# Hybrid decoder layer on one core: the transposes of the last pair's earlier outputs moved from steps 7 to 14 into steps 6 to 12

## The chip, the core and the metric

One core of one Trainium2 chip runs the whole layer as one program. The metric is the device time of one execution in microseconds. TensorE (PE, with its weight loads as PEld), VectorE (DVE), ScalarE (ACT), GpSimd (POOL) and SyncE (SP, which here only issues transfers) each run an instruction stream of their own, in order, and wait for each other through semaphores.

## What is computed

A decoder layer on 1024 tokens of width 1024 in float32: two kinds of self-attention side by side, cross-attention over 256 memory tokens, an MLP, and a final norm. Cut to what matters here:

```python
h = rmsnorm(x); qa, ka, va, qf, kf, vf, gate = split(h @ w_in)
ya = dilated_attention(qa, ka, va)               # 8 heads of 64, three dilations mixed, causal
yf = forgetting_attention(qf, kf, vf, log_f)     # 8 heads of 64, causal, decaying bias
x = x + concat(ya, yf) @ w_out
x = x + cross_attention(rmsnorm(x), rmsnorm(mem))
x = x + relu(rmsnorm(x) @ w_up)**2 @ w_down
return rmsnorm(x)
```

## The kernel before, in words

The 16 heads are worked off as 8 pairs. A pair has 16 steps (STEPS): a step is one block of 128 queries of one head against its causal keys, 1 to 8 blocks of 128. For the last pair (LAST_PAIR, pair 7) the number of key blocks by step is LAST_BLOCKS = 1, 2, 1, 2, 3, 4, 3, 4, 6, 8, 7, 8, 7, 6, 5, 5 for steps 0 to 15.

Step u consists of: scores QK(u) on PE into one of two PSUM regions psS (L945, L946), the row maximum with the mask added on DVE (L1870), the exponential on ACT into S or S_odd (L1471), transposes T(u) of the probabilities on PE (L1057), the copy pT on ACT (L1501, in two halves from step 8 on, L1499), the product PV(u) on PE into psO (L1127), and on DVE the reciprocal of the row sum (L1901) and the scaled output written into X (L1905). The steps overlap: pair_steps writes one list of events, and the streams of PE, ACT and DVE each walk the same list and take out of it what is theirs. For the last pair one step of the list reads QK(u+1), T(u), a "head" where there is one, the projection's products G, the transposes Y or the early products P, and PV(u). So whatever PE does at Y stands ahead of PV(u), QK(u+2) and T(u+1) in its stream.

ACT takes from T(u) the copy pT(u) and then the exponential of step u+1; from a head or a Y it takes the copy out of PSUM; from PV of steps 1, 4, 7 and 10 (OUT_STEPS) one rounding of a block of w_out (block_hi, L1482). DVE takes from QK(u+1) the maximum of step u+1, from a head or a Y a subtraction, from PV(u) the output of step u, and in OUT_STEPS a subtraction for the block of w_out (L1738).

The earlier pairs fill PE's idle time with the projection of the next pair. The last pair has only the rest of its own projection to do (37 products of 128x512, L934, in steps 0 to 4, OWN_STEPS). The second of its last two heads, the event ("head", 5, 1), falls in step 6: ACT copies khh twice (L1445), DVE makes klb (L1790) and raises tile_out, which says that both banks psG are free.

What the change moves are the events Y. For the output product the attention's output has to be transposed: 8 tiles t of 128 tokens. Columns 0 to 895 (pairs 0 to 6) are finished before the last pair begins; Y(2t) transposes 4 blocks of tile t into psG[0] and Y(2t+1) 3 blocks into psG[1] (L1096, so 7 transposes a tile, 56 in all). ACT copies each bank to act_hi (L1487) and DVE subtracts to act_lo (L1738), which raises y_lo and frees the bank. The waits on PE:

```python
if u == 0:
    pe.wait_ge(o_out, p * 16)
    pe.wait_ge(tile_out, body_tile(p, -1))
if u >= 2:
    pe.wait_ge(y_lo, u - 1)
```

Here u is the number of the half tile, 0 to 15: the first waits for the second head, each from the third on waits until the half two before it, in the same bank, has been split by ACT and DVE. Events P are products of the output projection done early (out_product, L1033): 6 of them (EARLY_PRODUCTS), for tile 0, after the last Y.

On SP, after the blocks 0 to 3 of w_out (L783; block n+1 waits until DVE has split block n), each finished tile t of Y lets the residual x be loaded over X[:, t, 0:896] (L790), then two more blocks of w_out follow. POOL does nothing in this stretch.

After the 16 steps PE transposes the last pair's own outputs, 4 tiles (L1168), does 36 more early products of tiles 0 and 1, transposes the other 4, and goes on with the output projection.

Of the kernel before, what the change touches and what calls it, by code (L numbers as in the profile page):

```python
# [36 lines left out]
TT = T // P  # L37
# [46 lines left out]
def gaps():  # L84


    room = []
    for u in range(STEPS):
        n, n1 = KEY_BLOCKS[u], KEY_BLOCKS[(u + 1) % STEPS]
        first = 1.0 + 0.15 * n  # L90
        room += [first, max(0.2, 2.3 + 0.18 * n1 - 0.07 * n - first)]
    return room


def pair_steps(kind):

    has_next = kind != LAST_PAIR
    every = PRODUCTS * len(PAIR_TILES)
    first, room, total = {FULL: (0, gaps(), every), SHORT: (0, gaps(), SHORT_PRODUCTS),
                          LAST_PAIR: (SHORT_PRODUCTS, [1.0] * 2 * OWN_STEPS + [0.0] * 2 * (STEPS - OWN_STEPS),
                                      every - SHORT_PRODUCTS)}[kind]
    order = []
    done = early = 0  # L110
    complete = second = None
    for u in range(STEPS):
        if u + 1 < STEPS or kind == FULL:
            order.append(("QK", u + 1))
        order.append(("T", u))
        if u in VT_STEPS[kind] and has_next:
            order.append(("VT", VT_STEPS[kind].index(u)))
        if u < 2 and has_next:
            order.append(("last", u))
        if second is not None:  # L120
            order.append(("head", second, 1))
            second = None
        if complete is not None:
            if kind == LAST_PAIR:
                order.append(("head", complete, 0))
                second = complete
            else:
                order.append(("tile", complete))
            complete = None
        for part in range(2):  # L130
            upto = round(total * sum(room[:2 * u + part + 1]) / sum(room))
            while done < upto:
                j, r0 = divmod(first + done, PRODUCTS)
                r1 = min(PRODUCTS, r0 + upto - done)
                order.append(("G", j, r0, r1))
                if r1 == PRODUCTS:
                    complete = j
                done += r1 - r0
            if not has_next:
                if u in Y_STEPS and part == 0:  # L140
                    order += [("Y", 2 * Y_STEPS.index(u) + half) for half in range(2)]
                elif u > Y_STEPS[-1] and part == 0:
                    upto = round(EARLY_PRODUCTS * (u - Y_STEPS[-1]) / (STEPS - 1 - Y_STEPS[-1]))
                    while early < upto:
                        t, r0 = divmod(early, Y_PRODUCTS)
                        r1 = min(Y_PRODUCTS, r0 + upto - early)
                        order.append(("P", t, r0, r1))
                        early += r1 - r0
            if part == 0:
                if u + 1 == STEPS and kind == SHORT:  # L150
                    order.append(("QK", STEPS))
                order.append(("PV", u))
                if u + 2 == STEPS and kind == SHORT:
                    order.append(("head", complete, 0))
                    complete = None
                if u + 1 == STEPS and kind == SHORT:
                    order.append(("head", PAIR_TILES.index((K_, 0)), 1))
    return order
# [21 lines left out]

Y_STEPS = (7, 8, 9, 10, 11, 12, 13, 14)
Y_PRODUCTS = 3 * (PAIRS - 1)
EARLY_PRODUCTS = 6

# [79 lines left out]
def hybrid_layer(nc, x, mem, g_mix, w_in, b_forget, w_out, g_xattn, g_mem, w_xq, w_xk, w_xv, w_xo,  # L266
# [131 lines left out]
    with ExitStack() as ctx:  # L398
# [512 lines left out]
        def _(pe):  # L911
# [132 lines left out]
            def pair_pe(p, par, which):  # L1044
                has_next = which != LAST_PAIR
                steps = pair_steps(which)
                if p == 0:
                    ahead = next(ev for ev in steps if ev[0] == "G")
# [343 lines left out]
        def _(act):  # L1392
# [96 lines left out]
            def pair_act(p, par, which):  # L1489
                has_next = which != LAST_PAIR  # L1490
                for ev in pair_steps(which):
                    kind, u = ev[0], ev[1]
                    if kind == "T":
# [242 lines left out]
        def _(dve):  # L1736
# [152 lines left out]
            def pair_dve(p, par, which, col, next_col):  # L1889
                has_next = which != LAST_PAIR  # L1890
                if not has_next:
                    dve.wait_ge(last_mask_loaded, 16)
                for ev in pair_steps(which):
                    kind, u = ev[0], ev[1]
                    h, qb = step_of(which, u)
# [461 lines left out]
```

## Time and profile before

| | before |
|---|---|
| median of 3 runs | 1614.35 us (1612.99 to 1614.55) |
| the profiled execution: its own time | 1615.15 us |
| the profiled execution: span in the trace | 1613.4 us |
| PE busy | 1569.9 us, 97% |
| DVE busy | 969.9 us, 60% |
| ACT busy | 721.8 us, 45% |
| mean granted TensorE clock | 0.993 |

Times in the trace are microseconds from the start of the span. In a row of the timeline the first number is the start, the second how long the merged instructions took, xN their number, and the bracket the idle time of the engine before them and who ended it. Successive matmuls overlap in the trace, because each record holds the filling and the draining of the array: the pitch of a group is the distance from its start to the start of what PE does next. In a row of stretches the time an engine was busy is followed by its number of instructions, and then come the granted clock of TensorE (1.00 is 2.4 GHz, 0.50 is 1.2 GHz), the DMA share and GB/s.

### The profile page before, as it was taken

How to read it: one execution, taken by the hardware profiler on the slowest of the kernel's cores; microseconds unless marked ns; L12 is line 12 of the kernel's file. 1: busy time of each engine (PE TensorE's matmuls, PEld its weight loads, DVE VectorE, ACT ScalarE, POOL GpSimd, SP SyncE). 2: the span in 40 equal slices, each digit the busy share in tenths (PEclk: the TensorE clock that was granted, in tenths of full speed). 3: DMA queues.
4: the chain of work that ended last, by engine and by line, in shares of the span. 5: the costliest groups of instructions: out<-in, count | busy, mean ns of one | idle time of the engine just before them, and what ended most of it. 6: DMA issues, size and time to landing. Idle time of an engine off the chain costs nothing.

```text
span 1613.4 us, 20975 instructions
## 1 busy us (share of the span) xinstructions
PE 1569.9 (97%) x8168; PEld 1333.4 (83%) x8168; DVE 969.9 (60%) x1583; ACT 721.8 (45%) x1154; POOL 65.1 (4%) x100
## 2 busy tenths in 40 slices
PE   6999999999999999999999998999999989999998
PEld 5888888888888788898888886788888878888886
DVE  6544444444444443663244568888888877576877
ACT  5645555455554651342132355566666631212113
POOL 0000000000000000000000000222222200000000
PEclk9999999999999899999999999999999999999999
DMA  5211110111100133052120041677777799776754
GB/s 189 56 27 29 28 27 16 27 29 29 27 17 26 39 127 109 27 156 78 39 66 1 30 140 48 245 236 237 253 253 253 272 393 360 280 285 227 255 196 157
DMA packets 153948, 213.32 MB, mean 132 GB/s; under 512 B 6480, under 2 KB 91600, under 8 KB 153840
## 3 DMA queue, kind: packets, MB, share of 16 engines
q1 hardware_dynamic: 137984, 153.34, 28.8%
q0 software_dynamic: 15872, 58.73, 9.9%
q8 instruction: 61, 1.00, 0.3%
q14 instruction: 31, 0.25, 0.0%
HBM read 144.80 MB, written 67.76 MB: 132 GB/s over the span
## 4 chain that ended last, share of the span: by engine, by line
PE 86%; DVE 5%; ACT 3%; SPq 2%; DMA 2%; issue 1%; DVEq 0%; ACTq 0%
PE psG L934 14%; PE psS L1383 8%; PE psO L1306 7%; PE psO L1127 7%; PE psG L1306 5%; PE psG L1383 5%; PE psO L1383 4%; PE psS L1306 4%; PE psG L916 4%; PE psG L917 4%; PE psG L918 4%; PE psS L1057 4%; PE psG L1033 3%; PE psS L946 2%; PE psS L945 2%; PE psG L1257 2%
## 5 line engine op out<-in xcount | busy, mean ns | idle before, releaser
L1127 PEld LDWEIGHTS psO<-V,pT 128*128 128x128 f32 x1152 | 147.8, 193 | 16.6 <-ACT pT L1501 6.6
L1501 ACT ACTIVATE pT<-psS 128x128 f32<-128x128 f32 (+7 forms) x128 | 80.1, 625 | 160.7 <-PE psS L1057 160.6
L1127 PE MATMUL psO<-V,pT 128*128 128x64 f32 x1152 | 145.4, 272 | 2.5 <-ACT pT L1501 2.4
L934 PE MATMUL psG<-act_hi,w_lo 128*128 128x512 f32 x344 | 144.1, 419 | 0.0
L934 PE MATMUL psG<-act_hi,w_hi 128*128 128x512 f32 x344 | 142.0, 413 | 0.0
L934 PE MATMUL psG<-act_lo,w_hi 128*128 128x512 f32 x344 | 139.1, 404 | 0.0
L1471 ACT ACTIVATE S<-S,row_max 128x128 f32<-128x128 f32 (+6 forms) x120 | 92.5, 771 | 70.6 <-DVE row_max L1870 70.6
L1870 DVE CUSTOM_DVE_ANT_1 S<-psS,X 128x256 f32<-128x256 f32 (+4 forms) x98 | 80.5, 821 | 59.5 <-PE psS L946 59.2
L1383 PE MATMUL psS<-opB_hi,act_hi 128*128 128x512 f32 x320 | 100.3, 389 | 2.2 <-DMA act_hi<-op_rows 2.2
L1738 DVE TENSOR_TENSOR w_lo<-raw,w_hi 128x1024 fp32r<-128x1024 f32 x61 | 74.5, 1222 | 38.2 <-ACT w_hi L1396 22.8
L1905 DVE TENSOR_SCALAR X<-psO,row_inv 128x64 f32<-128x64 f32 x128 | 36.3, 284 | 92.8 <-PE psO L1127 89.9
L1057 PE MATMUL psS<-ident,S 128*128 128x128 f32 x537 | 80.1, 276 | 1.8 <-ACT S L1471 1.6
L902 POOL DMA_DIRECT2D op_rows<-a_hi x48 | 32.5, 678 | 1121.4 <-ACT a_hi L1717 1059.2
L1482 ACT ACTIVATE w_hi<-raw 128x1024 fp32r<-128x1024 f32 x35 | 36.7, 1055 | 90.9 <-PE psG L918 72.6
L934 PEld LDWEIGHTS psG<-act_lo,w_hi 128*128 128x128 f32 x344 | 65.0, 189 | 9.8
L1383 PEld LDWEIGHTS psS<-opB_hi,act_hi 128*128 128x128 f32 x320 | 60.1, 188 | 15.1 <-DMA act_hi<-op_rows 2.6
L934 PEld LDWEIGHTS psG<-act_hi,w_lo 128*128 128x128 f32 x344 | 65.0, 189 | 8.5
L934 PEld LDWEIGHTS psG<-act_hi,w_hi 128*128 128x128 f32 x344 | 65.3, 190 | 7.8
L1057 PEld LDWEIGHTS psS<-ident,S 128*128 128x128 f32 x537 | 63.3, 142 | 8.1 <-ACT S L1471 3.4
L1699 ACT ACTIVATE asq<-asq 128x512 f32<-128x512 f32 x49 | 31.0, 633 | 84.7 <-DVE asq L2215 84.7
L945 PE MATMUL psS<-khh,qhl 128*128 128x512 f32 (+3 forms) x192 | 66.6, 347 | 0.2 <-DVE V L1824 0.2
L946 PE MATMUL psS<-klb,qb 68*128 68x512 f32 (+3 forms) x192 | 65.4, 352 | 0.0
(331 smaller groups left out, 3980.2 us busy)
## 6 DMA issues: line engine op xcount, KB each, us to landing
act_hi<-op_rows SPq DMA_DIRECT2D x38, 1024.0 KB, 7.6
act_lo<-op_rows SPq DMA_DIRECT2D x18, 1024.0 KB, 7.4
wf<-in_w_up_dram SPq DMA_DIRECT2D x32, 512.0 KB, 5.3
op_rows<-a_hi POOLq DMA_DIRECT2D x16, 1024.0 KB, 6.5
op_rows<-a_lo POOLq DMA_DIRECT2D x16, 1024.0 KB, 7.8
raw<-in_w_in_dram SPq DMA_DIRECT2D x22, 512.0 KB, 4.0
op_rows<-a_hi POOLq DMA_DIRECT2D x16, 512.0 KB, 3.4
op_rows<-a_lo POOLq DMA_DIRECT2D x16, 512.0 KB, 4.3
```

Source lines behind the costliest of these rows:

```text
L916: nc.tensor.matmul(dst, sh, mh, start=(k == 0), stop=False)
L934: mm = nc.tensor.matmul(dst, a, b, start=(r == 0), stop=(r == 23))
L945: nc.tensor.matmul(dst, qhl[par][h][:, rows_q], khh[par][h][:, keys], start=True, stop=False)
L946: mm = nc.tensor.matmul(dst, qb_[par][h][:, rows_q], klb[par][h][:, keys], start=False, stop=True)
L1057: mm = nc.tensor.transpose(psS[u % 2][:, b * P:(b + 1) * P], S_of(which, u)[:, b * P:(b + 1) * P], ident[:])
L1127: mm = nc.tensor.matmul(psO[:, u % 2, 0:HEAD], pT[:, b * P:(b + 1) * P], V[par][:, b, h * HEAD:(h + 1) * HEAD], start=(b == 0), stop=(b == ...
L1306: mm = nc.tensor.matmul(up_bank(q, name), a[:, cs], b[:, k, :], start=(opens and k == 0 and r == 0), stop=(k == 3 and r == 2), skip_group_ ...
L1383: mm = nc.tensor.matmul(part_bank(n, s), a_op[a][:, k, tok], b_op[b][:, k, :], start=(k == 0 and r == 0), stop=(k == 3 and r == 2))
L1471: nc.scalar.activation(S_of(which, u), S_of(which, u), ACT.Exp, bias=row_max[:, u % 2:u % 2 + 1], scale=-1.0, accum_out=row_sum[:, u % 2:u ...
L1501: nc.scalar.activation(pT[:, first:n], psS[u % 2][:, first:n], ACT.Copy).then_inc(pT_done, 1)
L1738: nc.vector.tensor_tensor(dst, src, hi.bitcast(f32), ALU.subtract).then_inc(sem_, 1)
L1870: nc.vector.tensor_tensor_reduce(out=blocks(S_of(which, u)), in0=blocks(psS[u % 2][:, 0:n * P]), in1=rows, scale=-1.0, scalar=3.0e38, op0= ...
```

## The change

Y_STEPS says at which step each of the 8 tiles is transposed. Before, one tile stands at each of the steps 7 to 14. After, three tiles stand at step 6, two at step 7, and one at each of the steps 8, 10 and 12; steps 9, 11, 13 and 14 have none. The list comprehension is rewritten so that one step can hold several tiles. Since the early products are spread over the steps behind the last of Y_STEPS, their six products, all at step 15 before, come two at each of the steps 13, 14 and 15.

```diff
             if not has_next:
                 if u in Y_STEPS and part == 0:
-                    order += [("Y", 2 * Y_STEPS.index(u) + half) for half in range(2)]
+                    order += [("Y", 2 * t + half) for t in range(TT) if Y_STEPS[t] == u for half in range(2)]
                 elif u > Y_STEPS[-1] and part == 0:
                     upto = round(EARLY_PRODUCTS * (u - Y_STEPS[-1]) / (STEPS - 1 - Y_STEPS[-1]))
                     while early < upto:
...
-Y_STEPS = (7, 8, 9, 10, 11, 12, 13, 14)
+Y_STEPS = (6, 6, 6, 7, 7, 8, 10, 12)
 Y_PRODUCTS = 3 * (PAIRS - 1)
 EARLY_PRODUCTS = 6
```

## Rows read from the trace of the kernel before

**Rows 1.** The page, part 4: the chain that ended last, by engine.

```profile
PE 86%; DVE 5%; ACT 3%; SPq 2%; DMA 2%; issue 1%; DVEq 0%; ACTq 0%
```

**Rows 2.** Busy time by stretch; columns PE, PEld, DVE, ACT, POOL, clock, DMA.

```profile
545.00:550.00 5.00, 4.10 (x25) 2.92 (x24) 2.97 (x9) 2.73 (x5) 0.00 (x0) 1.00 0.00 0
...
550.50:551.00 0.50, 0.46 (x3) 0.08 (x1) 0.00 (x0) 0.49 (x2) 0.00 (x0) 0.54 0.97 311
...
564.00:564.50 0.50, 0.50 (x7) 0.50 (x5) 0.00 (x0) 0.50 (x4) 0.00 (x0) 0.80 0.86 324
...
580.00:585.00 5.00, 4.90 (x40) 4.48 (x41) 3.35 (x10) 3.24 (x8) 0.00 (x0) 1.00 0.27 92
```

**Rows 3.** The chain of waits, late steps and last step: start, us, what.

```profile
586.50 0.49 ACT act_hi L1487
...
587.01 0.42 DVE act_lo L1738
...
587.62 0.55 DVE act_lo L1738
...
590.25 0.49 ACT act_hi L1487
...
591.51 1.66 PE psG L1033 x6
```

**Rows 4.** Timeline of steps 6 to 8: start, us, engine, line [idle before].

```profile
550.27 0.69 PE L1057 MATMUL psS<-ident,S 128*128 128x128 f32 x3 [0.36 <-ACT S L1471]
...
551.87 1.54 PE L1127 MATMUL psO<-V,pT 128*128 128x64 f32 x6 [0.91 <-ACT pT L1501]
...
553.17 0.77 PE L945 MATMUL psS<-khh,qhl 128*128 128x512 f32 x1
...
553.96 1.20 ACT L1445 ACTIVATE khh<-psG 64x512 fp32r<-64x512 f32 x2
...
554.60 1.05 PE L1057 MATMUL psS<-ident,S_odd 128*128 128x128 f32 x4
555.26 0.69 DVE L1790 TENSOR_TENSOR klb<-psG,khh 64x512 fp32r<-64x512 f32 x1 [2.17 <-ACT khh L1445]
...
556.10 1.73 PE L1096 MATMUL psG<-ident,X 128*128 128x128 f32 x7 [0.44 <-DVE klb L1790]
556.26 0.95 DVE L1870 CUSTOM_DVE_ANT_0 S<-psS,last_mask 128x768 f32<-128x768 f32 x1
...
557.62 1.80 PE L1127 MATMUL psO<-V,pT 128*128 128x64 f32 x8
...
558.18 0.96 ACT L1487 ACTIVATE act_hi<-psG 128x512 fp32r<-128x512 f32 x2
558.79 1.15 DVE L1738 TENSOR_TENSOR act_lo<-psG,act_hi 128x512 fp32r<-128x512 f32 x2 [1.58 <-ACT act_hi L1487]
...
561.03 1.48 PE L1057 MATMUL psS<-ident,S 128*128 128x128 f32 x6
...
562.31 1.70 PE L1096 MATMUL psG<-ident,X 128*128 128x128 f32 x7
```

**Rows 5.** Timeline of step 10, into 11, and the end of step 15.

```profile
570.51 0.93 PE L1057 MATMUL psS<-ident,S 128*128 128x128 f32 x7
...
571.15 0.60 ACT L1499 ACTIVATE pT<-psS 128x512 f32<-128x512 f32 x1 [1.38 <-PE psS L1057]
...
571.28 0.93 PE L1096 MATMUL psG<-ident,X 128*128 128x128 f32 x7
...
572.04 1.67 PE L1127 MATMUL psO<-V,pT 128*128 128x64 f32 x14
...
573.52 0.48 PE L945 MATMUL psS<-khh,qhl 128*128 128x512 f32 x1
...
574.44 1.04 PE L1057 MATMUL psS<-ident,S_odd 128*128 128x128 f32 x8
...
594.06 0.61 PE L1168 MATMUL psS<-ident,X 128*128 128x128 f32 x4
```

## The prediction, made before the changed kernel was run

> **What bounds the kernel now.** I read the page first, then the stretches, the chain and last the timeline of the last pair. On the page the chain that ended last is PE for 86% of the span [rows 1], so a delay of PE anywhere is a delay of the end unless something waits it out. The stretches [rows 2] show the exception: in the last pair PE, without a projection to fill its gaps, is busy for 4.10 of 5 us before its clock falls to half (1.2 GHz) at about 550.54 (mean 0.54 from 550.5 to 551); it is back at 2.4 GHz at about 564.2 (mean 0.80 from 564 to 564.5). Later PE is busy for 4.90 of 5 us. The chain of waits of the late steps [rows 3] nevertheless names ACT and DVE: per step ACT's copy of a Y tile (0.49 us until the next link) and DVE's two subtractions (0.61 us from start to start, then 0.55), 1.65 us in all, in front of the output and the next maximum. From one such copy to the next are 590.25 - 586.50 = 3.75 us. So two things limit a late step at once: PE's own work, and a chain that passes through the Y tile. The timeline of steps 6 to 8 [rows 4] gives the prices at half clock and the order in which things are ready, that of steps 10 and 11 [rows 5] the prices at full clock.
>
> **Step 6: the wait comes first.** The new first Y stands behind T(6), which ends at 550.27 + 0.69 = 550.96 [rows 4], and it waits for the second head. ACT copies that head at 553.96, behind the exponential of step 7, DVE makes klb from 555.26, and the first Y of before starts at 556.10, held by exactly that klb [rows 4]. Nothing that the change moves stands ahead of that head on ACT or DVE, so the first Y after starts at 556.10 too, but PE now has nothing to do from 550.96 on: PV(6), QK(8) and T(7), which PE did in that time (pitches 1.30, 1.43 and about 1.0 us [rows 4]), are queued behind it.
>
> **Step 6: three tiles through two banks.** At half clock a tile is 1.52 us (557.62 - 556.10 for 7 transposes [rows 4]). A bank is refilled only when ACT and DVE have split it: the third half tile can start after 4 transposes (data at about 557.2), 0.61 us of ACT (558.79 - 558.18 [rows 4]), 0.61 of DVE [rows 3] and about 0.13 to release PE, at 558.6; the fifth by the same round of 2.5 us at 561.15. The sixth ends at 562.65. Then PV(6), QK(8), T(7) end at 566.25, and the first tile of step 7 at 567.8.
>
> **Step 7: the second tile waits for the exponential.** It needs the bank that ACT empties only after the exponential of step 8 (in ACT's stream that stands in T(7), ahead of the Y). QK(8) is done at 565.4, the maximum (0.95 us [rows 4]) at 566.6, the copy pT(7) at 567.15, the exponential (before, from the maximum's end at 557.21 to ACT's next work at 558.18, 0.97 us [rows 4]) at 568.1, the split 1.35 us later: the half tile starts at 569.5, after a gap of 1.7 us. If the clock is back by then, the other half ends at 570.35, and PV(7), QK(9), T(8) take 0.84 + 1.05 + 0.66 us at the full-clock pitches of [rows 5] (PV 0.211 a block, 1.48 over 7; QK 0.131, 0.92 over 7; T 0.11, 0.77 over 7): T(8) ends at 572.9. Before, it made room for the next Y at 562.31 [rows 4]. **Cost up to there: 10.6 us**, for four more tiles done.
>
> **Steps 8 to 15: what comes back.** Before, from 562.31 to the transposes of the last outputs at 594.06 [rows 5] it took 31.75 us. After, PE's own work there is 52 blocks of PV (11.0 us), 38 of QK (5.0), 46 of T (5.1), three tiles at 0.77 (2.3) and six products at 0.28 (1.7; 1.66 for six [rows 3]): 25.1 us. The products moved to steps 13 and 14 cost PE the same; they fill time in which it would wait for the copy pT, and their inputs are split before (the last half tile, of step 12). To this come waits. In a step without Y, PV cannot start until the first copy is done: 571.15 + 0.60 - 570.51 = 1.24 us after T starts [rows 5], where T itself takes 0.88 for 8 blocks, so some 0.4 us in each of steps 9, 11 and 15; the splits of the tiles at 8 and 10 and the work on w_out (it stays at steps 7 and 10) add some 0.4 more. I take 1.6 us: 26.7 in all. Before, the same PE work and four tiles more (28.2) and 0.95 us for the 1.9 us at half clock leave 2.6 us of waits. **Gain: 31.75 - 26.7 = 5.05 us.** Bounds: 6.65 without any wait, 4.05 with the waits of before.
>
> **The clock.** The trace shows one return, 8.1 us after PE's last gap (556.10 to 564.2 [rows 2, 4]), and one fall, out of a stretch with PE busy for 82%. After, PE works without a gap from 561.15 to 567.8, then stands for 1.7 us. Early end: the clock comes back about when that gap begins and stays; the sum is 10.6 - 5.05 = +5.5 us. Late end: the gap counts, and the 8.1 us run from 569.5 to 577.6. Then the second tile of step 7, PV(7), QK(9) and T(8) go at half clock (1.52 + 3.41 + 1.28 [rows 4], T(8) ends at 575.7, 2.8 us later), step 8 loses another 0.95, and the sum is +9.3. I take a little over a quarter of the way, +1.1: the clock returns and is lost for a few us after the gap, as half of PV(7), QK(9), T(8) at half clock.
>
> The page "TensorE: Matmul & The Clock Gate" of the Trainium skill, section "A second HAM failure mode: psum-queue depth-cycling", tells of a kernel whose cycling through PSUM banks left small gaps on PE, so that the clock went up and down again and again. That is what three tiles through two banks do here; by that rule the sum would be nearer to the late end, +9.3, and by the one return of this trace nearer to the early end, +5.5. The fall in this trace, without a gap of over 1 us, agrees with the rule.
>
> **What costs nothing.** The loads of x that follow the tiles on SP: their readers are the residual additions behind the end of step 15. A tile done earlier only moves them into a burst behind block 3 of w_out, which itself waits for DVE's work of step 7, some 12 us later than before, and is needed at step 10, another 10 us on. If it landed late, ACT would wait at step 10 and the maximum of step 12 behind it, by less than a us. The blocks of w_out behind the x loads are read after the last pair. POOL issues nothing there. Behind step 15 PE does 36 products and goes on in order; everything after it shifts as a whole.
>
> **The sum.** +10.6 - 5.05 + 1.1 = +6.6 us on the span of 1613.4. The profiled execution took 1615.15 us, 0.8 over the median of the runs shown (1614.35); what lies around the span does not change, so I set the 6.6 on the median: **1620.9 us, 0.4% slower**. About 0.2%, 3.2 us, can be told from no change.
>
> **Rivals.**
> 1. The clock stays at half until 577.6 or is lost again: 1614.35 + 9.3 = 1623.7, more if steps 9 and 11, now thinner on PE, let it fall once more. For it: the 5 us of idle PE at its start and the two kinds of gaps. Against: from 561.15 on PE is denser than before 556. Chance 0.22.
> 2. Not slower: the transposes, 42 in a row, bring the clock back at once, before the third half tile. Place: 556.1 to 559. The same walk at full clock then has the third half tile at 558.1, T(7) done at 562.9, the second tile of step 7 at 565.9 (still behind the exponential), T(8) done at 569.2: cost 6.9 instead of 10.6, net +1.9, or +0.3 with the upper gain of 6.65: 1614.6 to 1616.2. It decides if the low clock ends before 559. Against: before, it took 8.1 us of PE work, and here 5 idle us come first. Chance 0.10.
> 3. The late steps are held by the chain alone, PE by nothing: steps 9, 11, 13 and 14 then take 3.75 - 1.65 = 2.1 us, steps 8, 10 and 12 the 3.75, step 15 to the end 3.8, 23.5 in all, a gain of 8.25 and a net of +2.35: 1616.7. For it: the chain [rows 3]; against: PE's 4.90 of 5 us [rows 2], and 25.1 us of PE work. Chance 0.08; only together with rival 2 would it be faster, by 1.35 us, and for over 0.2% the wait for the head would have to be gone too.
>
> **How the numbers follow.** Forecast +4 to +8 us: 0.60; rival 1: 0.22; rival 2: 0.10; rival 3: 0.08. The range goes from 1616.4 (rival 3, with 0.3 to spare) to 1624.8 (the late end and 1.1 over it); it leaves out rival 2 and about a quarter of rival 1. Slower by over 0.2%: forecast and rival 1 and a small part of the others, 0.84. Within: 0.13. Faster: 0.03.
>
> **What the profile after would show.** Right: PE idle from 551 to 556 ahead of the first transposes, whose releaser is klb; PV(6) at about 562.7 instead of 551.87; DVE's act_lo as releaser of PE between the tiles of step 6; the second tile of step 7 at about 569.5 behind a gap; T(8) done at 573 to 576; after it, steps without Y at 3 to 3.8 us each with PE busy for over 90%; the last outputs' transposes at about 600.7. Wrong: PV(6) ahead of the first Y, a clock of 1.00 before 560, or late steps well under 3 us.

## The result, and the profile after

After the change the median is 1619.82 us (1619.27 to 1620.52, 6 runs) against 1613.67 us (1612.04 to 1614.55, 6 runs) before: a ratio of 1.0039, 95% interval 1.0028 to 1.0051, so 6.15 us slower. The prediction was 1620.9 us and 0.4% slower. Two executions of the experiments below took far longer than all others of the same kernel (five tiles at step 7: 1964 us; one tile at step 6: 4178 us) and are in none of the ratios.

The page says little of it: PE's share of the chain is the same as before [rows 1], and the span is 4.3 us longer.

```profile
span 1617.7 us, 20975 instructions
...
PE 86%; DVE 5%; ACT 4%; SPq 2%; issue 2%; DMA 1%; DVEq 0%
```

The place is the last pair. The stretches of the changed kernel, in the columns of [rows 2]:

```profile
551.00:556.00 5.00, 1.04 (x5) 1.07 (x6) 1.60 (x5) 2.00 (x4) 0.00 (x0) 0.60 0.02 8
556.00:560.00 4.00, 2.46 (x12) 1.66 (x10) 1.92 (x4) 2.17 (x4) 0.00 (x0) 0.50 0.00 0
560.00:565.00 5.00, 5.00 (x22) 4.81 (x23) 2.42 (x6) 1.09 (x2) 0.00 (x0) 0.50 0.00 0
565.00:570.00 5.00, 3.27 (x25) 2.94 (x24) 2.32 (x6) 3.73 (x8) 0.00 (x0) 0.93 0.00 0
570.00:575.00 5.00, 4.94 (x38) 4.37 (x37) 3.17 (x7) 3.31 (x7) 0.00 (x0) 1.00 0.37 88
```

From 551 to 556 PE is busy for 1.04 of 5 us, and up to 560 for 2.46 of 4. The clock falls at 552.0 (mean 0.60 over 551 to 556) and is back at 565.7 (mean 0.93 over 565 to 570): 13.7 us at half clock, as long as before (550.54 to 564.2 [rows 2]). The timeline of steps 6 to 8, which answers to [rows 4]; in this execution everything in the pair lies 1.13 us earlier than before (T(6) at 549.14 instead of 550.27), so that distances from T(6) are to be compared:

```profile
549.14 0.55 PE L1057 MATMUL psS<-ident,S 128*128 128x128 f32 x3 [0.37 <-ACT S L1471]
...
554.12 0.69 DVE L1790 TENSOR_TENSOR klb<-psG,khh 64x512 fp32r<-64x512 f32 x1 [2.17 <-ACT khh L1445]
...
554.96 1.73 PE L1096 MATMUL psG<-ident,X 128*128 128x128 f32 x7 [5.27 <-DVE klb L1790]
...
557.46 1.75 PE L1096 MATMUL psG<-ident,X 128*128 128x128 f32 x7 [0.77 <-DVE act_lo L1738]
...
559.98 1.75 PE L1096 MATMUL psG<-ident,X 128*128 128x128 f32 x7 [0.77 <-DVE act_lo L1738]
...
561.53 1.38 PE L1127 MATMUL psO<-V,pT 128*128 128x64 f32 x6
...
564.10 1.05 PE L1057 MATMUL psS<-ident,S_odd 128*128 128x128 f32 x4
...
564.94 1.28 PE L1096 MATMUL psG<-ident,X 128*128 128x128 f32 x7
...
565.68 0.93 ACT L1471 ACTIVATE S<-S,row_max 128x768 f32<-128x768 f32 x1
...
567.96 1.01 PE L1096 MATMUL psG<-ident,X 128*128 128x128 f32 x7 [1.74 <-DVE act_lo L1738]
...
570.64 0.82 PE L1057 MATMUL psS<-ident,S 128*128 128x128 f32 x6
...
571.30 0.93 PE L1096 MATMUL psG<-ident,X 128*128 128x128 f32 x7
```

The first Y starts 5.82 us after T(6), as far behind it as before (556.10 - 550.27 = 5.83 [rows 4]), but now PE has been idle for 5.27 us ahead of it, released by klb. The second and third tile each wait 0.77 us for act_lo, and the second tile of step 7 waits 1.74 us, behind the exponential that ACT starts at 565.68. PV(6) stands 12.39 us behind T(6) instead of 1.60, and T(8) makes room for the next Y at 571.30, 22.16 us behind T(6) instead of 12.04: 10.1 us later, with four more tiles done.

The late steps give part of it back. A step without Y (step 11 and the start of 12), and the transposes of the last outputs, in the timeline that answers to [rows 5]:

```profile
582.63 1.04 PE L1057 MATMUL psS<-ident,S_odd 128*128 128x128 f32 x8
...
583.92 2.00 PE L1127 MATMUL psO<-V,pT 128*128 128x64 f32 x16 [0.25 <-ACT pT L1499]
...
585.73 0.48 PE L945 MATMUL psS<-khh,qhl 128*128 128x512 f32 x1
...
586.89 0.98 PE L1057 MATMUL psS<-ident,S 128*128 128x128 f32 x7 [0.21 <-ACT S L1471]
...
599.01 0.61 PE L1168 MATMUL psS<-ident,X 128*128 128x128 f32 x4
```

From 571.30 to 599.01 are 27.71 us; before it was 31.75 (562.31 to 594.06 [rows 4, 5]), so 4.04 us come back. From T(6) to the transposes of the last outputs it is 49.87 us instead of 43.79: +6.08 us. The rest of this pair of executions (T(6) 1.13 us earlier, and 0.65 us less behind the pair) is what one execution differs from another by; the medians, 6.15 us apart, agree with the difference inside the pair.

### The profile page after: what moved, and what is told of

It is laid out like the page before. It is cut to its first block, busy times and chain, and to the rows that moved or that the text cites. A ratio compares the mean times of both kernels' runs of the same rounds, so it can differ in the third digit from the quotient of the medians.

```text
span 1617.7 us, 20975 instructions
## 1 busy us (share of the span) xinstructions
PE 1568.9 (97%) x8168; PEld 1331.6 (82%) x8168; DVE 970.3 (60%) x1583; ACT 722.5 (45%) x1154; POOL 65.0 (4%) x100
## 4 chain that ended last, share of the span: by engine, by line
PE 86%; DVE 5%; ACT 4%; SPq 2%; issue 2%; DMA 1%; DVEq 0%
PE psG L934 13%; PE psS L1383 8%; PE psO L1306 7%; PE psO L1127 7%; PE psG L1306 5%; PE psS L1306 5%; PE psG L1383 4%; PE psO L1383 4%; PE psG L916 4%; PE psS L1057 4%; PE psG L918 4%; PE psG L917 4%; PE psG L1033 3%; PE psS L946 2%; PE psS L945 2%; PE psG L1257 2%
```

## The experiments

"T(6) to end" below is the time in the profiled execution from the start of T(6) to the transposes of the last pair's own outputs, 43.79 us before the change and 49.87 after. The time at half clock is that of the last pair in the same execution, worked out from the granted clock of the stretches. Ratios are to the kernel before, on the same chip.

| kernel | ratio, 95% interval | T(6) to end, us | at half clock, us |
|---|---|---|---|
| before | | 43.79 | 13.7 |
| changed | 1.0039 (1.0028 to 1.0051) | 49.87 | 13.7 |
| five tiles at step 7 | 1.0045 (1.0031 to 1.0059) | 51.30 | 23.9 |
| products at step 15 | 1.0047 (1.0030 to 1.0064) | 51.80 | 20.5 |
| one tile at step 6 | 1.0027 (1.0017 to 1.0037) | 47.67 | 17.1 |
| heads at step 5 | 1.0041 (1.0026 to 1.0055) | 47.70 | 13.7 |
| changed, one wait filled | 1.0041 (1.0028 to 1.0054) | 52.18 | 17.1 |
| before, waits filled | 0.9998 (0.9989 to 1.0007) | 43.01 | 0 |
| tiles behind PV(6) | 1.0040 (1.0025 to 1.0055) | 49.75 | 17.1 |
| projection over 6 steps | 1.0003 (0.9994 to 1.0012) | 45.18 | 10.2 |
| changed, all waits filled | 1.0018 (1.0008 to 1.0027) | 47.07 | 0 |
| tiles split | 0.9998 (0.9989 to 1.0007) | 42.21 | 6.8 |

### The wait for the head alone: one tile at step 6

Against the kernel before (the list comprehension, not shown, is that of the change):

```diff
-Y_STEPS = (7, 8, 9, 10, 11, 12, 13, 14)
+Y_STEPS = (6, 8, 9, 10, 11, 12, 13, 14)
```

> Before, with one tile alone moved: the first stands at step 6, none at step 7, the others and the products as before. It takes the wait for the second head without the three tiles in two banks. Theory: PV(6), QK(8) and T(7), 3.8 us at half clock, are queued behind klb, step 7 gets some of it back at full clock; T(8) ends 2.7 to 3.5 us later than before, all later steps as before, about 1616.8 us (+0.2%). PE is idle for some 5 us ahead of its first Y. Rival (the loss of the change comes from the banks, the wait for the head costs nothing because the softmax chain would make PE wait anyway): 1613.7 to 1614.2 us.

Measured: 1.0027, 1618.0 us. PE's timeline (T(6), the first Y, PV(6), the next Y):

```profile
550.30 0.90 PE L1057 MATMUL psS<-ident,S 128*128 128x128 f32 x3 [0.37 <-ACT S L1471]
556.11 1.73 PE L1096 MATMUL psG<-ident,X 128*128 128x128 f32 x7 [4.91 <-DVE klb L1790]
557.63 1.38 PE L1127 MATMUL psO<-V,pT 128*128 128x64 f32 x6
...
566.79 1.12 PE L1096 MATMUL psG<-ident,X 128*128 128x128 f32 x7
```

The first Y is again 5.81 us behind T(6), behind 4.91 us of idle PE; PV(6) comes after it. The next Y stands 16.49 us behind T(6) instead of 12.04. T(6) to end is 3.9 us longer than before, a little over the 2.7 to 3.5 expected; 3.4 us more at half clock go with it. So one tile in front of that wait, without any round through the banks, already costs over 60% of what the change costs, the longer half clock included. The rival falls.

### The same tiles behind the wait: five tiles at step 7

```diff
-Y_STEPS = (6, 6, 6, 7, 7, 8, 10, 12)
+Y_STEPS = (7, 7, 7, 7, 7, 8, 10, 12)
```

> The changed kernel with the three tiles of step 6 moved into step 7, behind PV(6), QK(8) and T(7): tiles at 7, 7, 7, 7, 7, 8, 10, 12. Theory (idle PE at several places: the wait for the second head, and then half tiles that wait for their bank, of which each round through ACT and DVE takes 2.5 us at half clock): only the wait for the head is covered again, but all five tiles now queue behind the exponential of step 8, so the transposes end about 1.4 us sooner than after the change; about 1618.4 us, 0.3% over before. PE between 550 and 555.5 works as before, and its gaps lie between the tiles of step 7. Rival (the wait for the head is the whole loss): the 5.3 us of idle PE come back, 1614.5 us, no difference from before.

Measured: 1.0045, five runs from 1617.9 to 1623.1 us with a median of 1622.3: no better than the change. The transposes of step 7, and the stretches:

```profile
556.18 1.73 PE L1096 MATMUL psG<-ident,X 128*128 128x128 f32 x7 [0.44 <-DVE klb L1790]
559.62 1.75 PE L1096 MATMUL psG<-ident,X 128*128 128x128 f32 x7 [1.71 <-DVE act_lo L1738]
...
564.68 1.75 PE L1096 MATMUL psG<-ident,X 128*128 128x128 f32 x7 [0.77 <-DVE act_lo L1738]
567.21 1.76 PE L1096 MATMUL psG<-ident,X 128*128 128x128 f32 x7 [0.77 <-DVE act_lo L1738]
```

```profile
551.00:556.00 5.00, 3.78 (x14) 3.19 (x14) 2.30 (x7) 3.11 (x7) 0.00 (x0) 0.51 0.19 73
...
565.00:570.00 5.00, 4.23 (x21) 3.83 (x19) 2.25 (x5) 2.69 (x5) 0.00 (x0) 0.50 0.00 0
570.00:575.00 5.00, 5.00 (x21) 4.51 (x21) 2.86 (x6) 2.17 (x4) 0.00 (x0) 0.50 0.29 80
```

The idle time ahead of the first Y is down to 0.44 us, as before [rows 4], but now each of the other four tiles waits: 1.71 us behind the exponential of step 8, then about 0.77 three times. All of it runs at half clock, and T(8) and the tile of step 8 too: it lasts until 575.0, and with 23.9 us 10 us longer than after the change. The rival (the wait for the head is the whole loss) falls; my own 1618.4 was 4 us too low, and it had no term for a longer half clock. One of the five runs, 1617.9 us, is near where I had put it; its granted clock is 0.991, that of the other four 0.990.

### The wait shortened: both heads at step 5

```diff
                 order.append(("head", complete, 0))
-                second = complete
+                if complete == len(PAIR_TILES) - 1:
+                    order.append(("head", complete, 1))
+                else:
+                    second = complete
```

> The changed kernel with both copies of the second head's keys in step 5 instead of one in step 5 and one in step 6, so that klb, for which the first Y waits, is made some 2.7 us sooner. Theory: the first Y starts 2.7 us sooner after T(6) (idle PE 2.5 us instead of 5.3), everything after it shifts by that, about 1617.1 us. Rival (the wait for the head is covered by the half clock or by the chain of later steps): no change from 1619.8 us.

In the trace the first Y waits 2.64 us instead of 5.27:

```profile
553.29 1.73 PE L1099 MATMUL psG<-ident,X 128*128 128x128 f32 x7 [2.64 <-DVE klb L1793]
556.25 1.75 PE L1099 MATMUL psG<-ident,X 128*128 128x128 f32 x7 [1.23 <-DVE act_lo L1741]
```

T(6) to end is 47.70 us, 2.17 less than after the change, with the same 13.7 us at half clock; 2.7 were expected (the second tile now waits 1.23 us instead of 0.77). The times do not show it: 1618.6 to 1622.2 us over 5 runs, median 1619.6, which is the number of the rival. The profiled execution (1618.64 us) is only 0.9 us under that of the change (1619.51 us), since its T(6) starts 0.96 us later. The mean granted clock does not sort these runs: 0.990 goes with 1618.8 us, 0.991 with 1619.6 to 1622.2 and 0.993 with 1618.6. So one trace shows that a shorter wait makes the pair shorter; that it makes the kernel faster is not shown.

### What is queued behind it: the tiles of step 6 behind PV(6)

```diff
-                if u in Y_STEPS and part == 0:
+                if u in Y_STEPS and u != 6 and part == 0:
...
                 order.append(("PV", u))
+                if not has_next and u == 6:
+                    order += [("Y", 2 * t + half) for t in range(TT) if Y_STEPS[t] == u for half in range(2)]
```

> The changed kernel with the three tiles of step 6 behind PV(6) instead of ahead of it, in all three streams. Theory (what is queued behind the wait for the second head is PV(6), QK(8) and T(7)): PV(6), 1.3 us at half clock, is done in the wait, so T(6) to the transposes of the last outputs takes 48.6 us instead of 49.9; about 1618.5 us, if the low clock lasts as long. Rival (what is queued there does not matter, the transposes and their banks do): 49.9 us as after the change.

```profile
551.94 1.54 PE L1129 MATMUL psO<-V,pT 128*128 128x64 f32 x6 [1.05 <-ACT pT L1503]
...
564.02 0.85 PE L1059 MATMUL psS<-ident,S_odd 128*128 128x128 f32 x4
...
567.70 1.57 PE L1098 MATMUL psG<-ident,X 128*128 128x128 f32 x7 [2.07 <-DVE act_lo L1740]
569.07 1.81 PE L1129 MATMUL psO<-V,pT 128*128 128x64 f32 x8
```

PV(6) starts at 551.94, inside the wait, and T(7) starts 13.68 us behind T(6) (550.34) instead of 14.96: the 1.3 us expected. But then the clock, back at about 564.5, falls once more at about 567.9, behind the 2.07 us for which the second tile of step 7 waits; PV(7) takes 1.81 us from 569.07 instead of 1.00, and at the end 0.1 us is left of the gain. The time (1.0040) is that of the change, and 49.75 us is the number of the rival. The trace shows the term of what is queued up to T(7), and a second fall of the clock behind it that took the gain back.

### The products: all six at step 15 again

```diff
-                    upto = round(EARLY_PRODUCTS * (u - Y_STEPS[-1]) / (STEPS - 1 - Y_STEPS[-1]))
+                    upto = EARLY_PRODUCTS if u == STEPS - 1 else 0
```

> The changed kernel with the six early products at step 15 again, as before the change, the tiles as changed. Theory (two products at each of steps 13 and 14 fill PE's wait for the copy pT): step 15 gets 1.0 us longer, steps 13 and 14 hardly shorter, so 0.6 to 0.8 us over the changed kernel, about 1620.5 us, and in the trace T(15) to PV(15) takes about 2.05 us instead of 1.29. Rival (PE has no free time there, the place of the products is indifferent): the same 1619.8 us, with steps 13 and 14 shorter by 0.5 us each.

PE's timeline (PV(13), PV(14), T(15), PV(15)) and two stretches:

```profile
594.83 1.55 PE L1127 MATMUL psO<-V,pT 128*128 128x64 f32 x12 [0.47 <-ACT pT L1499]
...
598.23 1.33 PE L1127 MATMUL psO<-V,pT 128*128 128x64 f32 x10 [0.58 <-ACT pT L1499]
599.40 0.72 PE L1057 MATMUL psS<-ident,S_odd 128*128 128x128 f32 x5
...
601.34 1.22 PE L1127 MATMUL psO<-V,pT 128*128 128x64 f32 x10
```

```profile
565.00:570.00 5.00, 3.54 (x19) 3.14 (x19) 2.12 (x4) 2.38 (x5) 0.00 (x0) 0.73 0.00 0
570.00:575.00 5.00, 5.00 (x28) 4.51 (x28) 3.78 (x7) 2.89 (x6) 0.00 (x0) 0.66 0.03 8
```

T(15) to PV(15) is 1.94 us instead of 1.29 after the change (596.55 to 597.84 there), and PE waits 0.47 and 0.58 us for pT in steps 13 and 14, time that the products filled. So in the trace the spread of the products is worth about 0.65 us to the changed kernel; the time (1.0047) cannot be told from that of the change (1.0039). T(6) to end is 1.9 us longer in the trace. Besides the 0.65 us the clock goes with it: the first low stretch lasts until 567.7, and here too it fell a second time: from 570 to 575 the mean is 0.66, so 3.4 us at half.

### The clock taken away: waits filled with transposes that nobody reads

```diff
         order.append(("T", u))
+        if not has_next and (u, 1) in FILLS:
+            order.append(("D", FILLS[u, 1], u))
...
+                    elif kind == "D":
+                        pe.wait_ge(o_out, p * 16 + (ev[2] - 1))
+                        for _ in range(u):
+                            nc.tensor.transpose(psO[:, ev[2] % 2, P:2 * P], ident[:], ident[:])
```

Three kernels have such transposes: the kernel before, the changed kernel with its longest wait filled, and the changed kernel with all of them filled. They add work to PE and take none out.

> The kernel before with transposes of the identity added on PE, which nobody reads, in its waits: 6 behind T(5), 3 ahead of T(6), 7 behind T(6), 3 behind T(7). Theory (the clock falls at 550.5 because PE has gaps in steps 5 and 6, and its half clock costs up to 2 us of steps 7 and 8): no fall, T(6) to the transposes of the last outputs 41.5 to 42.5 us instead of 43.8, about 1612 us. Rival (in these steps ACT and DVE set the pace, PE at half clock is fast enough): within 0.5 us of before, or slower by as much, because the added work stands in front of what becomes ready.

> The changed kernel with transposes of the identity added on PE, which nobody reads, where PE waits: 6 behind T(5), 3 ahead of T(6), 36 between T(6) and the first Y, into the bank of PSUM that the step's PV writes later. It keeps PE busy while it waits for the second head and moves nothing else. Theory (part of the loss is TensorE's half clock, which the idle PE brings or keeps): the clock stays at 2.4 GHz through steps 6 and 7, T(6) to the transposes of the last outputs takes about 46.5 us instead of 49.9, about 1616.6 us. Rival (the loss is the waits alone): the clock may stay high, but the rounds through ACT and DVE set the pace, and the time stays at 1619 to 1620 us.

> The changed kernel with transposes of the identity added on PE, which nobody reads, in all of its long waits: 6 behind T(5), 3 ahead of T(6), 45 between T(6) and the first Y, 8 ahead of the second and of the third tile of step 6, 14 ahead of the second tile of step 7. The waits stay, PE's clock should not. Theory (of the 6 us that the change costs, about half is half clock, the other half the waits themselves): the clock stays at 2.4 GHz to the end of the pair, T(6) to the transposes of the last outputs takes about 46.7 us instead of 49.9, about 1616.6 us. Rival (the rounds through ACT and DVE set the pace in steps 6 and 7 too, as the filled kernel before showed for its own steps): at least 49 us, 1619 us or more.

The kernel before, filled: PE at the tile of step 8, T(9) and T(12), and two of its stretches:

```profile
559.30 1.01 PE L1101 MATMUL psG<-ident,X 128*128 128x128 f32 x7
...
563.70 1.09 PE L1062 MATMUL psS<-ident,S_odd 128*128 128x128 f32 x8 [0.88 <-ACT S_odd L1480]
...
577.78 0.98 PE L1062 MATMUL psS<-ident,S 128*128 128x128 f32 x7 [0.31 <-ACT S L1480]
```

```profile
556.00:560.00 4.00, 3.99 (x31) 3.50 (x31) 2.38 (x7) 2.99 (x6) 0.00 (x0) 1.00 0.01 2
560.00:565.00 5.00, 3.93 (x28) 3.04 (x27) 3.21 (x6) 3.20 (x8) 0.00 (x0) 1.00 0.49 135
```

T(12) of the kernel before, not filled:

```profile
578.80 0.98 PE L1057 MATMUL psS<-ident,S 128*128 128x128 f32 x7
```

The clock stays at 2.4 GHz and the time stays the same: 0.9998. The filling holds nothing up, PV(6) comes 1.60 us behind T(6) (550.03) in both. PE gets ahead, and then waits: the tile of step 8 stands 9.27 us behind T(6) instead of 12.04, but T(9) waits 0.88 us for the exponential, and T(12) comes 27.75 us behind T(6) instead of 28.53. Of 2.8 us 0.8 are left, and 0.8 it is at the end (43.01 us against 43.79). So the 13.7 us at half clock cost the kernel before 0.8 us in the trace, because the rest is lost again in PE's later waits for the exponential. My theory for this run, 1.3 to 2.3 us, falls.

That half clock costs the kernel before nothing is not shown: the interval of the ratio leaves room for 1.5 us either way. And of the 59 executions of the kernel before that ran beside these experiments, the 27 with a mean clock of 0.993 took 1614.6 us in the mean, the 18 with 0.995 or 0.996 took 1612.7 us, 1.9 us less. The mean clock of an execution does not say in which stretch it was low, and the filled kernel, with 0.995 to 0.998 in nearly all its runs, has a median of 1613.8 us; so where these 1.9 us come from stays open.

The changed kernel with only the wait for the head filled keeps its clock until about 558 and then loses it in the gaps between the tiles, for 17 us: no gain (1.0041). Its five runs go from 1618.7 us at a mean clock of 0.997 to 1624.1 us at 0.992. Filled throughout:

```profile
556.36 0.95 PE L1106 MATMUL psG<-ident,X 128*128 128x128 f32 x7 [0.36 <-DVE klb L1804]
...
558.40 1.01 PE L1106 MATMUL psG<-ident,X 128*128 128x128 f32 x7 [0.21 <-DVE act_lo L1752]
...
566.54 1.01 PE L1106 MATMUL psG<-ident,X 128*128 128x128 f32 x7 [0.93 <-DVE act_lo L1752]
...
569.88 0.93 PE L1106 MATMUL psG<-ident,X 128*128 128x128 f32 x7
```

```profile
551.00:556.00 5.00, 5.00 (x46) 4.76 (x44) 2.13 (x6) 3.05 (x6) 0.00 (x0) 1.00 0.23 87
...
560.00:565.00 5.00, 4.81 (x41) 4.44 (x40) 3.26 (x8) 2.40 (x5) 0.00 (x0) 1.00 0.02 3
```

The waits are still there, now as filled time (the first Y 5.82 us behind T(6), which starts at 550.54, the rounds of the tiles 2.04 and 2.07 us, the second tile of step 7 at 16.0 us behind T(6)), but the clock is 1.00. In each of them PE still waits at the end (0.2 to 0.9 us), so the filling holds nothing up. The time is 1616.65 us (1.0018 against 1.0039), 3.2 us under the change, and the step 8 tile stands 19.34 us behind T(6) instead of 22.16. So of the 6.1 us some 3 go with the half clock, and some 3 are the waits themselves. From 569.88 to the last outputs (597.61) it takes 27.73 us, as in the changed kernel.

### Two tries at a faster kernel

Against the kernel before, shortened:

```diff
-                    order += [("Y", 2 * Y_STEPS.index(u) + half) for half in range(2)]
+                    order += [("Y", 2 * t + half) for t in range(TT) if Y_STEPS[t] == u and t != 1 for half in range(2)]
...
                 order.append(("PV", u))
+                if not has_next and u == Y_STEPS[1]:
+                    order += [("Y", 2), ("Y", 3)]
...
-Y_STEPS = (7, 8, 9, 10, 11, 12, 13, 14)
+Y_STEPS = (8, 8, 9, 10, 11, 12, 13, 14)
...
-OWN_STEPS = 5
+OWN_STEPS = 6
```

> A try at a faster kernel: the rest of the projection over 6 steps instead of 5, so that step 5 has products on PE, the heads at steps 6 and 7, tiles at 8, 8, 9, 10, 11, 12, 13, 14, the second tile of step 8 behind PV(8). Theory (PE without products from step 5 on loses its clock): the clock falls later or not, the second tile of step 8 costs about 1 us, together 0 to 2 us under before, 1612 to 1614 us. Rival (the heads at step 7 hold up QK and the maximum of step 8 on ACT and DVE): 1 to 3 us over before.

The half clock is 3.4 us shorter than before, and the time is that of before (1.0003). The trace shows the wait that the rival names, here on QK(8), which now stands behind the second head:

```profile
553.19 0.76 PE L947 MATMUL psS<-khh,qhl 128*128 128x512 f32 x1 [1.96 <-DVE klb L1792]
```

What the shorter half clock gave and what this wait took is not separated. The second try, against the kernel before, shortened:

```diff
+        n = u - Y_STEPS[0]
+        if not has_next and 0 < n <= TT:
+            order.append(("Z", 2 * n - 2))
         order.append(("T", u))
...
-                if u in Y_STEPS and part == 0:
-                    order += [("Y", 2 * Y_STEPS.index(u) + half) for half in range(2)]
-                elif u > Y_STEPS[-1] and part == 0:
+                if 0 < n <= TT and part == 0:
+                    order.append(("Y", 2 * n - 1))
+                if u > Y_STEPS[-1] and part == 0:
...
                 order.append(("PV", u))
+                if not has_next and 0 < n <= TT:
+                    order.append(("Z", 2 * n - 1))
+                if not has_next and 0 <= n < TT:
+                    order.append(("Y", 2 * n))
...
-                    elif kind == "Y":
+                    elif kind == "Z":
                         y_split(u)
```

Here n is u - 7, Y is the transposes with ACT's copy, and Z is DVE's split.

> A try at a kernel faster than both: the kernel before with each tile's two halves apart. In step u (7 to 14) the 4 transposes of the first half stand behind PV(u), the 3 of the second half in step u+1 between T and PV, where PE waits for the copy pT; DVE splits the first half only behind the maximum of step u+2, the second behind the output of its step. So no maximum waits for a split of the same step, and no tile for a head. Theory (PE's own 28.2 us from T(8) on are the floor, 2.6 us of waits and the split in front of the maximum stand on top): T(6) to the transposes of the last outputs takes 41 to 42 us instead of 43.8, about 1611.5 us. Rival (the chain through ACT and DVE keeps its length wherever the split stands): 43.5 us or more, no difference from before.

T(6) to end is 42.21 us, 1.6 less than before, not 41 to 42; in this trace the half clock is 6.9 us shorter too, so the 1.6 us may not be the split of the tiles alone (the kernel before with its clock kept high has 43.01 us). The median is 1613.07 us against 1613.75, the ratio over all runs 0.9998 (0.9989 to 1.0007): no measurable gain. No version beat the kernel before.

## Why the prediction was right, and which terms were off

**Step 6, the wait first: right.** The first Y came 5.82 us behind T(6) (predicted 5.83), released by klb, with PV(6), QK(8) and T(7) behind it. The run with one tile at step 6 shows that this costs 3.9 us without any round through the banks (with 3.4 us more at half clock).

**Three tiles through two banks: right.** The third half tile came 8.32 us behind T(6), the fifth 10.84 and PV(6) 12.39; predicted were 8.33, 10.88 and 12.38. The two waits of 0.77 us for act_lo are the round of 2.5 us.

**Step 7 behind the exponential: right, 0.4 us too long.** The gap was 1.74 us (predicted 1.7), the half tile 18.82 us behind T(6) (predicted 19.2).

**Cost up to T(8): 10.1 us, predicted 10.6.**

**The gain of the late steps: too large by a fifth.** 4.04 us instead of 5.05, at the lower bound that was given (4.05). The term that was off is the 1.6 us of waits; it was 2.6, as much as before. From T(11) to PV(11) it is 583.92 - 582.63 = 1.29 us, as estimated, but a PV that starts out of a wait then takes longer (585.73 - 583.92 = 1.81 us against 1.70 for the same 8 blocks before); and T(12) comes 1.16 us behind QK(13), whose 6 blocks take 0.79, because it waits for an exponential that is late by DVE's and ACT's work for w_out. By the prices of the prediction step 11, 586.89 - 582.63 = 4.26 us, holds 3.35 us of PE's work and 0.9 us of waits, and step 9, 4.24 us, holds 0.6 us of waits; 0.4 was given for each, and none for steps 13 and 14, which lose some 0.25 and 0.3. Steps 9 and 11 are thus outside the 3 to 3.8 us that the prediction named for a step without a tile, and such a step loses less than the tile's price.

**The clock: the term of 1.1 us was not there in the profiled execution.** It came back at 565.7, just ahead of the gap, and stayed: the early end. The 8.1 us from the last gap to the return, on which the late end rests, were not repeated: here it was 5.7 us (559.98 to 565.7), with the tiles behind PV(6) 3.3 us (561.19 to 564.5), with five tiles at step 7 7.8 us (567.21 to 575.0). The prediction also calls the return of the last pair the only one in the trace. The trace of before has another fall, at 1332.2 behind 2.13 us of idle PE, and another return, at 1335.6, 3.8 us after PE went on (mean clock 0.60 from 1332 to 1333, 0.70 from 1335 to 1336). That a second fall is possible was right: with the same tiles in steps 6 and 7 it fell again in two other kernels. These two terms, 1.0 and 1.1 us, and the 0.5 of the cost offset each other; that the sum, +6.6, met +6.15 closer than its parts did is luck.

**Rivals.** The late clock (1623.7) did not come true for the change, though a kernel with longer waits, five tiles at step 7, had it: 23.9 us at half clock, 1622.3 us. The rival "not slower" asked for a clock back at 2.4 GHz before 559, and after the change it was back at 565.7. With the waits filled the clock was never low, and the cost up to step 8's tile was 7.3 us (predicted 6.9) and the net 3.3 us in the trace (predicted 1.9): even then slower. Its upper end fails with the gain. That the late steps are held by the chain alone is excluded by their length: 27.7 us, not 23.5.

The page "TensorE: Matmul & The Clock Gate" of the Trainium skill, section "A second HAM failure mode: psum-queue depth-cycling", tells of a clock that goes up and down again with such cycling, and by that rule the prediction had the time nearer to the late end. The profile of the changed kernel does not agree, it has one low stretch in this pair; the runs with the products at step 15 and with the tiles behind PV(6), which have the same cycling, do (a second low stretch of 3.4 us each).

## What to carry to other kernels

An instruction moved to an earlier place in an in-order stream takes its wait along: look first at what releases it, and count everything that stood behind it and ran in that wait as part of the price. A wait hides work only as long as the work stands in front of it. Several refills of a buffer in one step wait for a full round through the other engines each (2.5 us here, of which PE stood idle for 0.77), while one refill per step is mostly hidden by the step.

## What the runs showed of the hardware

The same 13.7 us at half clock cost 0.8 us of the pair before the change (43.79 against 43.01 us filled; by the times nothing that can be told, 0.9998) and about 3 us after it (1.0039 against 1.0018 filled): in this pair half clock cost much only where PE was what the others waited for. Two kernels that are alike up to step 12 had 13.7 and 20.5 us at half clock in their profiles, and the mean clock of single runs of one kernel differed by 0.003 (before) to 0.005 (changed, one wait filled); how it comes out in an execution could not be foretold from the order of the work. Why it falls a second time in some executions and not in others stays open.
